# Neighbourhood attention for two heads at once, in halves of the TensorE array

**Trace summary.** One profiled execution on the slowest core, in us unless ns is written; L12 is line 12 of the kernel. 1 busy time (PEld: TensorE's weight loads), 2 busy tenths in 40 slices (PEclk: granted clock), 3 DMA queues, 4 the chain that ended last, 5 costly groups with the idle time before them and its releaser, 6 DMA issues. The chain is left out here.

```text
span 4389.3 us, 37523 instructions
## 1 busy us (share of the span) xinstructions
PE 3774.8 (86%) x14512; PEld 2235.1 (51%) x14512; DVE 1620.4 (37%) x2939; ACT 884.9 (20%) x1838; POOL 102.1 (2%) x108
## 2 busy tenths in 40 slices
PE   3978688888659488988989999996999989999995
PEld 1744355555644245656544444444677754444442
DVE  2323136666824214423333222224233433322223
ACT  2320111111110233435211111104222320111112
POOL 0000000000000000000000000001000000000000
PEclk9989899999779689989979999995999988999998
DMA  4130223344320200000459999952211047999994
GB/s 134 30 106 5 79 73 106 106 119 120 113 82 37 82 0 16 10 14 1 152 213 335 369 335 335 335 208 77 58 30 30 1 177 263 340 344 335 335 336 161
DMA packets 277078, 658.64 MB, mean 150 GB/s; under 512 B 36543, under 2 KB 188671, under 8 KB 260447
## 3 DMA queue, kind: packets, MB, share of 16 engines
q1 hardware_dynamic: 264158, 612.09, 40.1%
q0 software_dynamic: 12736, 44.06, 2.7%
HBM read 608.91 MB, written 46.81 MB: 149 GB/s over the span
## 5 line engine op out<-in xcount | busy, mean ns | idle before, releaser
L208 PE MATMUL PS<-W,hT 128*128 128x512 f32 x2368 | 1049.8, 597 | 15.8 <-DMA W<-in_ab_w_out 5.7
L208 PEld LDWEIGHTS PS<-W,hT 128*128 128x128 f32 x2368 | 447.9, 192 | 554.0 <-issue 547.3
L208 PE MATMUL PS<-W,e_aT 128*128 128x512 f32 x1024 | 450.3, 592 | 1.4 <-ACT e_aT L2307 1.4
L208 PE MATMUL PS<-hT,wq 128*128 128x512 f32 x576 | 274.5, 632 | 46.4 <-DMA wq<-in_w_in_b 19.2
L208 PEld LDWEIGHTS PS<-W,e_aT 128*128 128x128 f32 x1024 | 189.9, 190 | 217.2 <-issue 215.2
L2326 DVE TENSOR_SCALAR hT<-hT 128x512 f32<-128x512 f32 x64 | 27.3, 427 | 650.4 <-ACT hT L2302 650.4
L208 PEld LDWEIGHTS PS<-hT,wq 128*128 128x128 f32 x576 | 113.5, 202 | 201.5 <-issue 201.5
L2328 DVE RECIPROCAL hT<-hT 128x512 f32<-128x512 f32 x64 | 214.6, 3353 | 2.2
L392 DVE TENSOR_REDUCE st<-PS 128x1 f32<-128x768 f32 (+1 forms) x192 | 149.7, 779 | 145.3 <-PE PS L375 108.6
L2219 POOL DMA_INDIRECT hT<-h_dram,idx x64 | 60.7, 949 | 4048.4 <-DVE idx L2088 2864.0
L208 PE MATMUL PS<-hT,ws 128*128 128x384 f32 (+1 forms) x384 | 145.3, 532 | 9.9 <-DMA ws<-in_na_w_in 8.4
(11 more groups left out here) (368 smaller groups left out, 4788.2 us busy)
## 6 DMA issues: line engine op xcount, KB each, us to landing
W<-in_moe_w_gate SPq DMA_DIRECT2D x64, 2048.0 KB, 9.3
W<-in_moe_w_up SPq DMA_DIRECT2D x64, 2048.0 KB, 8.8
W<-in_moe_w_down SPq DMA_DIRECT2D x64, 2048.0 KB, 9.8
y_dram<-hT SPq DMA_DIRECT2D x64, 512.0 KB, 10.2
wq<-in_w_in_b SPq DMA_DIRECT2D x54, 512.0 KB, 6.1
OT<-in_w_ada SPq DMA_DIRECT2D x24, 1024.0 KB, 5.1
hT<-in_w_ada SPq DMA_DIRECT2D x24, 1024.0 KB, 5.2
ws<-in_na_w_in SPq DMA_DIRECT2D x24, 512.0 KB, 5.8
```

Source lines behind the costliest of these rows:

```text
L208: ins = T.matmul(out_ap, a, b, start=j == 0, stop=j == n - 1)
```

**Old kernel.**

- median of three runs: 4390.22 us
- profiled execution, its own time: 4391.23 us
- its span in the trace: 4389.3 us
- TensorE matmul busy: 3774.8 us (86%)
- VectorE busy: 1620.4 us (37%)
- ScalarE busy: 884.9 us (20%)
- mean granted TensorE clock: 0.92

**Reference program.**

```python
def mixer_na(h_ctx, h_lat, nbr_idx, rel_idx, w_in, w_out, rpb, need_ctx):
    ...
    def one_block(args):            # 128 queries, all heads
        qblk, ib, rb = args
        kg = jnp.take(k_l, ib, axis=2)
        vg = jnp.take(v_l, ib, axis=2)
        s_n = jnp.einsum('bhqd,bhqnd->bhqn', qblk, kg, ...) + rpb_flat[:, rb].astype(jnp.float32)
        s_c = jnp.einsum('bhqd,bhcd->bhqc', qblk, k_c, ...)
        p = jax.nn.softmax(jnp.concatenate([s_n, s_c], axis=-1), axis=-1).astype(v_l.dtype)
        return jnp.einsum('bhqn,bhqnd->bhqd', p[..., :nk], vg) + jnp.einsum('bhqc,bhcd->bhqd', p[..., nk:], v_c)
    ...
    out_lat = o.transpose(1, 0, 3, 2, 4).reshape(bsz, s, C_WIDTH) @ w_out
```

**Change tried.** A unit is now a pair of heads for 128 queries, 32 units in all. Queries and keys of the two heads lie in rows 0 to 63 and 64 to 127, without zeros, and each head's score matmul uses its 64 rows. The scores of a unit take banks 0 to 3, one buffer in all, and the probabilities of a unit lie in one buffer. VectorE adds the bias and takes the maximum for both heads in one instruction each. Values are multiplied for two units at once, each head in 64 columns of the array, with features as rows of the result; two heads' reciprocals are spread over 64 rows by matmuls with the identity, copied by ScalarE, and multiplied in by VectorE. The result stands turned, so the next stage leaves out its transposes of it. The order is now scores of a unit, then values of the two units before (after every second unit) and projections of the next pair, then the unit's transposes. The core of the diff:

```diff
-        hrow = [sb(ctx, f"hrow{n}", [P, D]) for n in range(2)]
+        hrows = sb(ctx, "hrows", [P, 2, D])
+        hrow = [hrows[:, n, :] for n in range(2)]
...
+        out_T = OT[:].rearrange("p t d -> p (t d)")[:, 2 * D:6 * D].rearrange("p (e s) -> p e s", e=KT)
         def neighbours(bias_t, spare):
+            E = NH // 2
...
+                kT = [sb(st, f"nkT{m}", [P, ALLT]) for m in range(2)]
                 vv = [sb(st, f"nv{m}", [P, NT, P]) for m in range(2)]
+                stat = [sb(st, f"nst{j}", [P, 8]) for j in range(4)]
+                inv, inv_got = sb(st, "ninv", [P, 2 * P]), sig("na.inv")
                 sp = spare[:].rearrange("p a d -> p (a d)")
+                Pr = sp[:, 0:2 * ALLT].rearrange("p (h k) -> p h k", h=2)
+                homes = [[sp[:, 2 * ALLT:4 * ALLT], OT[:, 0:2, :].rearrange("p a d -> p (a d)")[:, 0:2 * ALLT]],
+                         [hrows[:].rearrange("p a d -> p (a d)")[:, 0:2 * ALLT], sb(st, "nPT", [P, 2 * ALLT])[:]]]
+                PT = [[homes[r][hd].rearrange("p (b q) -> p b q", b=NT) for hd in range(2)] for r in range(2)]
+                S2 = PS[:, 0:4, :].rearrange("p (h b) c -> p h (b c)", h=2)
+                O_BANK, W_BANK = 6, 7
...
+                UNITS = E * LT
+                def pieces(x):
+                    e, n = divmod(x, LT)
+                    work = []
+                    if n % 2 == 0 and x >= 2:
+                        work.append(("values", x // 2 - 1))
+                    if e + 1 < E:
+                        work += [[("q", e + 1)], [("k", (e + 1, 0)), ("v", (e + 1, 0))], [("k", (e + 1, 1))],
+                                 [("v", (e + 1, 1))]][n]
+                    return work
+                order = [("q", 0), ("k", (0, 0)), ("k", (0, 1)), ("v", (0, 0)), ("v", (0, 1))]
+                for x in range(UNITS):
+                    order += [("score", x)] + pieces(x) + [("turn", x)]
+                order.append(("values", UNITS // 2 - 1))
+                V_TILES = [(0, 2), (2, NT)]
...
+                def groups(x):
+                    return [(4, [(0, j) for j in range(4)], False), (5, [(0, 4), (0, 5), (1, 4), (1, 5)], True),
+                            (4, [(1, j) for j in range(4)], False)]
...
+                            e, n = divmod(a, LT)
+                            if n == 0:
+                                T.wait_ge(*q_got.at(e))
+                                T.wait_ge(*k_got.at((e, 1)))
+                            if a:
+                                T.wait_ge(*probs.at((a - 1, 1)))
+                            for lo, hi, to in ((CTX, ALLT, 0), (0, CTX, SEQ)):
+                                for hd in range(2):
+                                    r = slice(64 * hd, 64 * hd + 64)
+                                    ins = T.matmul(S2[:, hd, to:to + hi - lo], qT[e % 2][r, n * P:(n + 1) * P],
+                                                   kT[e % 2][r, lo:hi], start=True, stop=True)
+                            ins.then_inc(*scores.up(a))
                         elif what == "turn":
+                            for i, (bank, blocks, by_v) in enumerate(groups(a)):
+                                T.wait_ge(*probs.at((a, 0 if i == 0 else 1)))
+                                if i == 0:
+                                    if a:
+                                        T.wait_ge(*PT_s.at((a - 1, 2)))
+                                elif i == 1:
+                                    if a:
+                                        T.wait_ge(*PT_v.at((a - 1, 1)))
+                                else:
+                                    T.wait_ge(*PT_s.at((a, 0)))
+                                for c, (hd, j) in enumerate(blocks):
+                                    ins = T.transpose(PS[:, bank, c * P:(c + 1) * P], Pr[:, hd, j * P:(j + 1) * P], ident[:])
+                                ins.then_inc(*turned.up((a, i)))
                         else:
+                            e, r = divmod(a, 2)
+                            x = 2 * a + 1
+                            if r == 0:
+                                T.wait_ge(*v_got.at((e, 1)))
+                            T.wait_ge(*PT_s.at((x, 2)))
+                            T.wait_ge(*PT_v.at((x, 1)))
+                            if a:
+                                T.wait_ge(*attended.at(a - 1))
+                            for j in range(NT):
+                                for hd in range(2):
+                                    T.matmul(PS[64 * hd:64 * hd + 64, O_BANK, 0:2 * P],
+                                             vv[e % 2][:, (j + CT) % NT, 64 * hd:64 * hd + 64], PT[a % 2][hd][:, j, :],
+                                             start=j == 0, stop=j == NT - 1)
+                            T.wait_ge(*recip.at(x))
+                            for u in range(2):
+                                for hd in range(2):
+                                    one = stat[(2 * a + u) % 4][:, 6 + hd:7 + hd]
+                                    ins = T.matmul(PS[64 * hd:64 * hd + 64, O_BANK, (2 + u) * P:(3 + u) * P],
+                                                   one.to_broadcast([P, 64]), ident[:], start=True, stop=True)
+                            ins.then_inc(*valued.up(a))
...
+                            if a >= 2:
+                                S.wait_ge(*scores.at((a - 1) * LT - 1))
                             S.wait_ge(*q_mm.at(a))
...
+                            x, st_ = a, stat[a % 4]
+                            S.wait_ge(*shift.at(x))
+                            for hd in range(2):
+                                if x:
+                                    S.wait_ge(*turned.at((x - 1, 2)))
+                                S.activation(Pr[:, hd, :], S2[:, hd, 0:ALLT], ACT.Exp, bias=st_[:, 2 + hd:3 + hd],
+                                             scale=1.0, accum_out=st_[:, 4 + hd:5 + hd]).then_inc(*probs.up((x, hd)))
+                            for i, (bank, blocks, by_v) in enumerate(groups(x)):
+                                if not by_v:
+                                    S.wait_ge(*turned.at((x, i)))
+                                    if x >= 4:
+                                        S.wait_ge(*valued.at(x // 2 - 2))
+                                    S.copy(PT[x // 2 % 2][blocks[0][0]][:, 0:4, x % 2 * P:(x % 2 + 1) * P],
+                                           PS[:, bank, :].rearrange("p (b q) -> p b q", b=4)).then_inc(*PT_s.up((x, i)))
+                        elif what == "values":
+                            S.wait_ge(*valued.at(a))
+                            if a:
+                                S.wait_ge(*attended.at(a - 1))
+                            S.copy(inv[:], PS[:, O_BANK, 2 * P:4 * P]).then_inc(*inv_got.up(a))
...
+                            b2 = bias_t[:].rearrange("p h r c -> p h (r c)")[
+                                :, 2 * e:2 * e + 2, (7 - 2 * n) * 64:(15 - 2 * n) * 64]
+                            V.tensor_tensor(S2[:, :, 0:SEQ], S2[:, :, 0:SEQ], b2, ALU.add).then_inc(*biased.up())
+                            V.wait_ge(*biased.last())
+                            if x >= 4:
+                                V.wait_ge(*valued.at(x // 2 - 2))
+                            V.tensor_reduce(st_[:, 0:2], S2[:, :, 0:ALLT], AX, ALU.max).then_inc(*largest.up())
+                            V.wait_ge(*largest.last())
+                            V.tensor_scalar(st_[:, 2:4], st_[:, 0:2], -1.0, None, ALU.mult).then_inc(*shift.up(x))
...
+                            V.reciprocal(st_[:, 6:8], st_[:, 4:6]).then_inc(*recip.up(x))
+                            V.wait_ge(*turned.at((x, 1)))
+                            if x >= 4:
+                                V.wait_ge(*valued.at(x // 2 - 2))
+                            for hd in range(2):
+                                V.tensor_copy(PT[x // 2 % 2][hd][:, 4:6, x % 2 * P:(x % 2 + 1) * P],
+                                              PS[:, 5, 2 * hd * P:2 * (hd + 1) * P].rearrange("p (b q) -> p b q", b=2)
+                                              ).then_inc(*PT_v.up((x, 1) if hd else None))
+                        elif what == "values":
+                            e, r = divmod(a, 2)
+                            V.wait_ge(*inv_got.at(a))
+                            V.tensor_tensor(out_T[:, e, r * 2 * P:(r + 1) * 2 * P], PS[:, O_BANK, 0:2 * P],
+                                            inv[:], ALU.mult).then_inc(*attended.up(a))
...
+            src_T = turned_in if turned_in is not None else hT
...
+                    if turned_in is None:
+                        turn(0)
+                        turn(1)
...
+                            mm_acc(PS[:, 4 + x % 3, :], [(src_T[:, k, n * P:(n + 1) * P], wo[c][:, k, :])
...
-        project_and_mix(1, A["na_w_out_2"][0], list(range(CT, NT)))
+        project_and_mix(1, A["na_w_out_2"][0], list(range(CT, NT)), out_T)
```

(130 more changed lines are left out.)

**Forecast.** TensorE was taken to set the neighbourhood stage's pace. Gains of 76 and 2 us against about 80 us of waits and 15 us of hand-offs, array-shape switches and clock loss led to 4410 us, range 4375 to 4490.

**After the run.** New time over old: 1.0051, so slower.

The changed kernel took 4409.24 us, the median of five runs (4396.62 to 4421.51), against 4388.35 us before: a ratio of 1.0051, 95% interval 1.0027 to 1.0075. Timed again on another occasion it took 4400.62 us (nine runs, 4391.65 to 4415.53), a ratio of 1.0029 [1.0017, 1.0040]. It is a little slower, and its runs lie 24 to 25 us apart, where those of before lie 6.5 to 12.5 us apart.

The account below looks back on a forecast made before the run.

Parts of the forecast that it names:

- the halves overlap: Neighbourhood stage on TensorE: two heads' matmuls run side by side in halves of the array; chance three in four.
- The gain, forecast at 76 us: Neighbourhood stage: scores fall from 10.4 to about 5.2 us, values to about 6; 9.5 us per pair, over eight pairs.
- projections and transposes stay: Neighbourhood stage, per pair of heads: TensorE's projections and transposes were taken as unchanged.
- The waits, forecast at 80 us: Neighbourhood stage: TensorE waits for exponentials with one score buffer; 57 us over seven pairs, about 20 last pair, plus start.
- exponentials behind projections: ScalarE's exponentials follow its projection copy: about 8 us in three of four units per pair, 57 us over seven pairs.
- those of the last pair of heads: Last pair in the neighbourhood stage: no projections fill the gap while TensorE waits for exponentials, about 20 us.
- Hand-offs, changes of array shape and clock, forecast at 15 us: Neighbourhood stage: hand-offs, switches between array shapes and some loss of clock together add 15 us.
- The rival, 4360 us if the exponentials hid better: Neighbourhood stage: halves overlap fully, exponentials hide better, 45 us of waits; no own chance, any faster result 0.23.
- The next stage's missing transposes: Ahead of the output projection: skipping the transposes saves about 2 us.

**Why the prediction was nearly right in time, with two terms too large.**

The main cause: working two heads side by side took 44.6 us of work off TensorE in the trace of the fastest run (442.06 to 397.49 us in the stage), and waits took it back: TensorE stood idle for 60.5 us in the stage, where it was 6.3 us before. More than half of that is ScalarE's order. ScalarE did a unit's exponentials only behind its copy of the q or v projection that TensorE was still computing, so TensorE, done with the projection, had to wait, and its clock fell besides. With the exponentials moved ahead of those copies, and nothing else, the kernel took 4356.45 us, 44.2 us less than the changed kernel's 4400.62 us beside it, and 0.9928 of the kernel before. Of the 44.2 us, 14.9 us came back when useless matmuls in the waits kept the clock up and the order stayed; the other 29.3 us are the waits, which shrank by 28.7 us (60.5 to 31.8 us idle).

- **The time.** 4410 us was forecast, slower; 4409.24 us and, timed again, 4400.62 us were measured, both slower than before beyond their intervals. (The forecast's terms, 76 and 2 us off, 80 and 15 us on, add up to 4407 us.) The mechanism, a gain of TensorE eaten by waits for exponentials, was right.
- **That the halves overlap** was given three chances in four. They do: scores of two heads take 1.56 us, where one head took 1.46 us, and the values of two heads start 0.01 us apart. With the heads' matmuls issued one head after the other the kernel took 41.4 us more; that serialized the values only.
- **The gain, forecast at 76 us,** was nearly right for the matmuls that it priced and too large for the stage. Count each pass from its start to the next start, or to its end where TensorE is idle then. With the exponentials moved, when no unit's scores ran at half clock, scores fell from 86.5 to 47.9 us and values with the sums of reciprocals from 84.5 to 51.1 us, 72.0 us in all. But the step took it that projections and transposes stay, and they did not: transposes rose from 42.3 to 54.3 us and projections from 228.8 to 232.3 us, so the whole gain was 56.6 us. The transposes now stand in short groups: the end of eight shows where a wait follows (1.04 us and not 0.87), the last one before the scores takes 0.1 us more where the shape of the array changes, and two groups in the last pair ran at half clock (2.97 us for twelve). In the trace of the changed kernel as it was, busy time was 12.0 us more than that, 5.5 us of it in four units' scores at half clock (2.93 us and not 1.56 each), and 44.6 us of the gain were left.
- **The waits, forecast at 80 us,** were too large too: 54 us were measured (60.5 less 6.3). The step priced 3.4 us from the end of a projection to the next scores, of which transposes would fill under 1 us. The trace shows 3.43 us (3300.28 to 3303.71 us), but transposes filled nearly 1.8 of them: idle were 1.41 + 0.23 us. So exponentials behind projections cost 37.3 us, where 57 was said, and those of the last pair of heads, which has no projection to cover them, 11.9 us, where 20 was said.
- **Hand-offs, changes of array shape and clock, forecast at 15 us,** were near that by the clock alone: with useless matmuls in the waits, the waits' ends left in place, the kernel took 4385.74 us, 14.9 us less, and no unit's scores were slow (4 of 32 and 12 of 32 in two traces of the changed kernel). The changes of shape come on top: some 80 in the stage, at about 0.1 us each, make about 8 us, an estimate; they are part of the busy time above.
- **That the time came so near is in part luck.** The gain was forecast 19 us too large (76 against 56.6 at full clock) and the waits 26 us too large (80 against 54), and these two errors nearly cancelled.
- **The rival, 4360 us if the exponentials hid better,** is what the kernel does once ScalarE's order lets them: 4356.45 us, with the same single buffer of scores. It gets there with 31.8 us idle and not with the 45 us of waits that the rival left.
- **The next stage's missing transposes**, put at 2 us, are two groups of 0.87 us between its output matmuls. About 4 us came back after the attention stage (it was 9.6 us longer and the span 5.5 us); the other 2 us were not separated.

**What to carry to other kernels.**

When work is taken off the engine that sets the pace, walk the in-order queues of the others and ask what each of their instructions stands behind. Here two exponentials behind a copy of a projection cost 44.2 us, more than the 31.5 us by which the change makes the kernel faster without that order (4387.97 before, 4356.45 us). Price also the work that is said to stay: cut into shorter groups it took 15.5 us more. A short wait on TensorE can be charged twice, for its own length and for passes at half clock after it. A wider spread of times between runs (24 us here, and 2 us in four runs with the exponentials moved) can be a sign of the second charge; count slow copies of one and the same matmul group in two traces.

**What the hardware showed that was not expected.**

- Waits as short as 1.6 and 0.2 us, around 0.7 us of transposes, were followed in some units by scores at 1.2 GHz (2.93 us and not 1.56); which units differed from run to run, 4 of 32 slow in a run of 4396.62 us and 12 of 32 in one of 4414.66 us, with idle time equal to 0.2 us.
- Useless 128-column matmuls in those waits kept the clock at 0.99 and took 14.9 us off the kernel.
- TensorE started the second head's matmuls, in the other half of the array, ahead of the first head's remaining ones, each time with three of them still to start: eight score passes issued head by head (four and four) took 1.57 us, as in turns; of twelve and twelve values passes the first nine ran before the other head's first.
- A change of the array's shape cost about 0.1 us, though no idle time shows there: the last transpose ahead of a unit's scores took 0.20 us to the next start, the others 0.11 us.
